# Decay sums of the gated delta rule: a transfer to all partitions and a GpSimd addition in place of TensorE products

### What does this kernel compute?

```python
gc = jnp.cumsum(g, axis=2)
gch = jnp.moveaxis(gc, 3, 2)
causal = jnp.tril(jnp.ones((C, C), dtype=bool))
strict = jnp.tril(jnp.ones((C, C), dtype=bool), -1)
decay = jnp.exp(jnp.where(causal, gch[..., :, None] - gch[..., None, :], -jnp.inf))
kb = k * beta[..., None]
lower = jnp.where(strict, jnp.einsum('bnihd,bnjhd->bnhij', kb, k) * decay, 0.0)
...
a_intra = jnp.einsum('bnihd,bnjhd->bnhij', q, k) * decay
```

### What does the change do?

The products of `decay_sums` are removed, and a head has 102 items of TensorE in place of 104. One product in the stage's beginning writes the running sums with chunk and head on the partitions; VectorE copies them to SBUF, and a transfer stores them in DRAM. For each head a transfer reads the head's 8 rows of 128 sums and writes them to all 128 partitions of `decay`; it waits until the head before has read `decay` for the last time. GpSimd adds the mask, behind its first tap of the head, and the exponentials then read and write `decay` in place.

```diff
-        ITEMS = 96 + 2 + 2 + 2 + 2
+        ITEMS = 96 + 2 + 2 + 2
...
+                def spread_sums(h):
+                    if h:
+                        sp.wait_ge(S["aT_ready"], 2 * h)
+                    sp.dma_start(decay, m.gc_scr[:, h:h + 1, :].rearrange("c o k -> o c k").to_broadcast([P, NC, P])
+                                 ).then_inc(S["sums_landed"], 16)
+
+                sp.wait_ge(S["sums_kept"], 1)
+                sp.dma_start(m.gc_scr.rearrange("c h k -> (c h) k"), X[0:64, :]).then_inc(S["sums_stored"], 16)
+                sp.wait_ge(S["sums_stored"], 16)
+                spread_sums(0)
                 for h in range(DNH):
                     if h + 2 < DNH:
                         load_chunk(sp, m, m.plan.index(("dn", h)) + 2)
...
                     if h >= 1:
                         sp.wait_ge(S["S_ready"], NC * h)
                         sp.dma_start(m.p_S[h - 1], S_[:, (h - 1) % 2, :]).then_inc(S_stored[(h - 1) % 2], 16)
+                    if h + 1 < DNH:
+                        spread_sums(h + 1)
                 sp.wait_ge(S["S_ready"], NC * DNH)
                 sp.dma_start(m.p_S[DNH - 1], S_[:, (DNH - 1) % 2, :]).then_inc(S_stored[1], 16)
                 for i in range(2):
...
                     pe.wait_ge(S["g_ready"], 1)
                     g = m.g_all[:, 0:NT, :].rearrange("p t h -> p (t h)")
                     nc.tensor.matmul(x[1][:, 0, 0:64], m.triu, g, start=True, stop=True)
+                    nc.tensor.matmul(x[1][0:64, 1, :], g, m.triu, start=True, stop=True)
                     nc.tensor.matmul(x[2][:, 0, 0:64], m.ones, g, start=True, stop=True).then_inc(S["gc_done"], 1)
 
                 beginnings = {0: turn_ba, 3: turn_conv, 6: gate_sums}
...
                     mm.then_inc(S["KK_done"], 1)
                     yield
 
-                def decay_sums(h):
-
-                    for u in range(2):
-                        nc.tensor.matmul(x[u], m.ident_b, bcast(m.mask_decay.unsqueeze(1), [P, 4, P]),
-                                         start=True, stop=False, skip_group_check=True)
-                        for c in range(4):
-                            mm = nc.tensor.matmul(x[u][:, c, :], bcast(m.g_all[:, 4 * u + c, h:h + 1], [P, P]), m.triu,
-                                                  start=False, stop=True, skip_group_check=True)
-                        mm.then_inc(S["R_done"], 1)
-                        yield
-
                 def turn_first(h, u):
 
                     pe.wait_ge(S["Tt_ready"], 2 * h + u + 1)
...
                             yield from project(h, part, j, weights)
                     yield from key_products(h, 0)
                     yield from square_sums(h, 0)
-                    yield from decay_sums(h)
                     for j in range(2):
                         yield from project(h, "v", j, weights)
                     yield from key_products(h, 1)
...
                 def exponentiate(h, u):
 
                     act.wait_ge(S["gates_ready"], 1)
-                    act.wait_ge(S["R_done"], 2 * h + u + 1)
-                    if h:
-                        act.wait_ge(S["aT_ready"], 2 * h)
+                    act.wait_ge(S["sums_masked"], h + 1)
                     for c in range(4 * u, 4 * u + 4):
-                        nc.scalar.activation(decay[:, c, :], x[u][:, c % 4, :], ACT.Exp,
+                        nc.scalar.activation(decay[:, c, :], decay[:, c, :], ACT.Exp,
                                              bias=neg_gc[:, c, h:h + 1]).then_inc(S["decay_ready"], 1)
 
                 def first_T(h):
...
                 dve.wait_ge(S["gc_done"], 1)
                 gc = x[1][:, 0, 0:64].rearrange("p (t h) -> p t h", h=DNH)
                 gt = x[2][:, 0, 0:64].rearrange("p (t h) -> p t h", h=DNH)
+                nc.vector.tensor_copy(X[0:64], x[1][0:64, 1, :]).then_inc(S["sums_kept"], 1)
                 step(nc.vector.tensor_copy(gcp, gc))
                 step(nc.vector.tensor_scalar(neg_gc, gc, -1.0, None, ALU.mult))
                 step(nc.vector.tensor_tensor(kd, gt, gcp, ALU.subtract))
...
                         pool.wait_ge(S["kv_ready"], 4 * h)
                     nc.gpsimd.tensor_tensor(root_nk, nk, plus_half, ALU.pow).then_inc(S["root_ready"], 1)
 
+                def mask_sums(h):
+
+                    pool.wait_ge(S["sums_landed"], 16 * (h + 1))
+                    nc.gpsimd.tensor_tensor(decay, decay, bcast(m.mask_decay.unsqueeze(1), [P, NC, P]), ALU.add
+                                            ).then_inc(S["sums_masked"], 1)
+
                 def masked(h, lev):
 
                     if lev == 0:
...
                     if h + 1 < DNH:
                         g = h + 1
                         tap0(g, "k")
+                        mask_sums(g)
                         tap0(g, "q")
                         root(g)
                         masked(g, 0)
...
     m.y_sample = out["y_sample"].rearrange("b t d -> (b t) d")
     m.w_e_gate, m.w_e_up, m.w_e_down = (a[n].rearrange("a e k n -> (a e) k n") for n in
                                         ("w_e_gate", "w_e_up", "w_e_down"))
+    m.gc_scr = nc.dram_tensor("gc_scratch", [NT, DNH, P], F32, kind="Internal").ap()
     m.h2_scr = nc.dram_tensor("h_scratch", [TOK, D], F32, kind="Internal").ap()
 
     ctx = ExitStack()
```

More of the change, by code:

```diff
@@ L965, in stage_deltanet @@
                        "evac_act ssq_done ssq_kept weight_ready root_ready tap0 conv_done silu_done squared "
-                       "R_done decay_ready KK_done U_ready QK_done kv_turned kv_ready "
+                       "decay_ready KK_done U_ready QK_done kv_turned kv_ready "
                        "aT_ready turned_T Tt_ready T_ready Us_ready M_done M_copied TMt_done blocks_ready "
@@ L970, in stage_deltanet @@
                        "tails_kept pool_step raw_zero tapped S_zero ba_zero ba_kept ba_turned rows_landed conv_turned "
-                       "conv_ready")
+                       "conv_ready sums_kept sums_stored sums_landed sums_masked")
         S_stored = [semaphore(nc, m, f"dn_S_stored{i}") for i in range(2)]
```

### What did one profiled run look like?

The page is one execution under the profiler, slowest core; times in us unless marked ns, Lnnn a source line. Parts: engine busy times, 40 slices in busy tenths (PEclk is TensorE's granted clock), DMA queues, the critical chain, the costliest instruction groups (busy, mean ns, idle before and its releaser), DMA issues. The chain is left out here.

```text
span 2864.9 us, 37486 instructions
## 1 busy us (share of the span) xinstructions
PE 2698.2 (94%) x15153; PEld 1821.4 (64%) x15153; DVE 943.1 (33%) x2004; ACT 557.3 (19%) x1309; POOL 395.1 (14%) x438
## 2 busy tenths in 40 slices
PE   6999999999899999999999889999997599999993
PEld 3555677667667777777777778888754344444441
DVE  4444344334334453344445241221123311111113
ACT  2122122212132232223222231111000011111110
POOL 3111211121221221112112100000000000000002
PEclk9999999999999999999999599999999699999997
DMA  6112211312101110111011356640211599999995
GB/s 242 38 37 81 87 45 53 92 53 78 49 5 27 32 32 1 32 32 31 1 32 32 121 180 213 215 151 23 89 68 36 221 421 423 421 424 413 411 408 210
DMA packets 162502, 398.08 MB, mean 139 GB/s; under 512 B 11579, under 2 KB 102971, under 8 KB 150019
## 3 DMA queue, kind: packets, MB, share of 16 engines
q1 hardware_dynamic: 147842, 361.14, 33.9%
q0 software_dynamic: 6176, 21.83, 2.0%
q10 hardware_dynamic: 8336, 13.03, 1.2%
HBM read 323.02 MB, written 73.14 MB: 138 GB/s over the span
## 5 line engine op out<-in xcount | busy, mean ns | idle before, releaser
L483 PE MATMUL at_p<-ring,hT 128*128 128x512 f32 x1152 | 539.2, 615 | 1.1 <-PEq L2846 1.1
L1064 PE MATMUL dn_p<-hT,ring 128*128 128x344 f32 x1536 | 476.0, 454 | 0.0
L483 PEld LDWEIGHTS at_p<-ring,hT 128*128 128x128 f32 x1152 | 304.1, 274 | 167.3 <-issue 90.8
L1064 PEld LDWEIGHTS dn_p<-hT,ring 128*128 128x128 f32 x1536 | 277.7, 190 | 116.5
L2015 PE MATMUL mx_prod<-hT,ring 128*128 128x256 f32 (+1 forms) x1024 | 232.8, 381 | 3.0 <-PEq L2846 3.0
L2015 PEld LDWEIGHTS mx_prod<-hT,ring 128*128 128x128 f32 x1024 | 194.4, 190 | 31.2 <-issue 3.1
L2015 PE MATMUL mx_prod<-oBT,ring 128*128 128x256 f32 (+1 forms) x512 | 118.2, 385 | 3.7 <-DMA ring<-in_w_out_b 3.7
L1677 POOL TENSOR_SCALAR ring<-ring,conv_w 128x1024 f32<-128x1024 f32 x24 | 68.3, 2847 | 364.2 <-ACT ring L1309 364.2
L2688 PE MATMUL ex_ps_g<-ring,ex_xT 128*128 128x512 f32 x256 | 115.0, 602 | 0.0
L2715 PE MATMUL ex_y_ps<-ring,ex_hidT 128*128 128x512 f32 x256 | 114.1, 599 | 0.0
L2701 PE MATMUL ex_ps_l<-ring,ex_xT 128*64 128x512 f32 x512 | 113.4, 595 | 0.0
(11 more groups left out here) (463 smaller groups left out, 3438.4 us busy)
## 6 DMA issues: line engine op xcount, KB each, us to landing
ring<-in_w_e_gate SPq DMA_DIRECT2D x32, 2048.0 KB, 13.6
ring<-in_w_e_up SPq DMA_DIRECT2D x32, 2048.0 KB, 15.6
ring<-in_w_e_down SPq DMA_DIRECT2D x32, 2048.0 KB, 17.3
y_scratch<-tails SPq DMA_DIRECT2D x16, 2048.0 KB, 8.4
ring<-in_w_in SPq DMA_DIRECT2D x13, 2048.0 KB, 14.4
ring<-in_w_in SPq DMA_DIRECT2D x32, 512.0 KB, 7.0
mx_w_a<-in_w_out_a SPq DMA_DIRECT2D x32, 256.0 KB, 2.7
y_scratch<-ex_y ACTq DMA_DIRECT2D x16, 512.0 KB, 11.3
```

Source lines behind the costliest of these rows:

```text
L483: mm = nc.tensor.matmul(bank, perm_tokens(m.hT, g, t, k), weights[:, k, :], start=(k == 0), stop=(k == KD - 1))
L1064: mm = nc.tensor.matmul(bankp[j][:, 0:C3], weights[:, k, WPOS[part], :], m.hT[:, k, j * C3:(j + 1) * C3], start=(k == 0), stop=(k == KD - 1))
```

### What were the times without the change?

| | us |
|---|---|
| time, median of 3 runs (2871.08 to 2873.15) | 2871.8 |
| the profiled execution's own time | 2866.65 |
| its span in the profile | 2864.9 |
| TensorE matmul busy | 2698.2 (94%) |
| TensorE weight load busy | 1821.4 (64%) |
| VectorE busy | 943.1 (33%) |
| ScalarE busy | 557.3 (19%) |
| GpSimd busy | 395.1 (14%) |

### Faster or slower?

The kernel needs nearly the same time, 0.5% more.

The kernel became slower: 2884.6 us, the median of 7 runs (2882.8 to 2890.7), against 2871.8 us before (7 runs beside them, 2866.8 to 2878.1). The ratio is 1.005, with a 95% interval of 1.0037 to 1.0062. The forecast was 2856 us.

What follows compares the result with a forecast made beforehand. TensorE was taken to bound the steady DeltaNet heads: 8 x 2.2 = 17.8 us gained, less some 2 us for the first head's chain and smaller waits, gave 2856 us, from 2849 to 2868 in 8 of 10 cases.

Steps and rivals of the forecast that it cites:

- The step that failed: Each head's 512 KB transfer to all partitions goes well ahead of use, when the transfer queue is little occupied; no cost.
- What the change takes off TensorE: Two mask products and sixteen passes of decay sums per DeltaNet head: 2.2 us a head, 17.8 us for eight.
- the first head's new chain: Copy, store, spread and addition before the first head's exponentials: some 2 us allowed for it and for smaller waits.
- The addition on GpSimd: One 128x1024 addition a head, about 2.7 us, beside VectorE's k taps; a delay of about 1.1 us is hidden.
- The strongest way to the other side: GpSimd's addition takes 5.4 us, VectorE's taps wait: TensorE loses 4.3 us a head, about 2889 us; slower by over 0.2%: 0.11.
- whatever comes off TensorE moves all behind it forward: In steady DeltaNet heads TensorE's projections show no idle before them, recurrence interleaved, so 2.2 us removed a head is gained.

### Why was the prediction wrong?

**The main cause.** The new transfer is slow, and while it runs TensorE's code comes late. For each head 512 KB go to 128 partitions from eight rows of 512 B that lie 4 KB apart in DRAM. That took 8.2 us and was issued in the levels of the triangular inverse, where TensorE runs through short products and uses code fastest (a packet of code every 3.7 to 5.8 us before the change, against one in 18 to 32 us elsewhere in the stage). TensorE stood still for up to 3.8 us with nothing of the program to wait for, 13.0 us in all against 3.4 before (11.1 of the 13.0 in four stalls beside the transfer), and behind three of the stalls it ran at the lower clock. Each stall ended 1.3 to 1.5 us after a code packet had landed. Sending the transfer later, in the recurrence, gave 2860.8 us (0.9964 of the time before beside it); keeping a head's rows together in DRAM, so that it lands in 3.7 us, gave 2866.7 us (0.9969); and the transfer alone, added to the kernel before, made that 2892.3 us, 20.1 us slower. The change as it stands took 2884.6 us against 2871.8.

**The step that failed.** The prediction said that the transfer goes "well ahead of the use, when the transfer queue has little else to do", and gave it no term in the sum. It is true that no one waited for its data in a steady head. But the queue with nothing else to do was that of the data. Code is on the profile's list of what the same 16 transfer engines move: a code packet, which took 0.9 to 1.6 us in this stage before, took 3.4 us in the middle of this transfer and began 8 us after the one before it, where the levels had one every 3.7 to 5.8 us before. With the transfer alone a code packet began in each of seven heads only 0.1 to 0.5 us before the transfer's end, up to 11 us after the one before it. So the term that was put at nothing was worth 20 us or more: 20.1 us with the transfer alone added to the kernel before, and 24 us between the change and the change with its transfer sent later. The page of before has these packets on it, a queue of instructions with 107 packets and 0.3% of the engines' time: small as a share, which hides that TensorE stands still when one is late.

The Trainium skill (Runtime: NRT & Kernel Launch, Instruction fetch mechanics) says that engines stream their code in blocks of 16 KiB over a transfer queue of their own, and that the cost of crossing a block is mostly hidden. The size agrees with the packets here; that the cost is hidden does not hold beside the slow transfer, with 11.1 us of standing. The Trainium skill (DMA: Bandwidth & Descriptors, Queues, rings and completion order) says that each transfer engine takes turns between its queues packet by packet; whether a packet of the profile is a packet in that sense no run here shows, and turns alone do not bound the delay: two code packets of the changed kernel, of 2.1 and 3.4 us, lay amid the transfer, and in the other five heads the next one began only 0.3 to 1.4 us before its end.

**What the change takes off TensorE: right.** Forecast were 2.2 us a head (2.22, which gives the 17.8 for eight); from a head's first key products to its second ones the time fell from 15.84 to 13.71 us, 2.1 us. The 2 us allowed for the first head's new chain did not show: there the same way fell from 16.81 to 14.84 us (with the rows kept together only to 16.39 us).

**The addition on GpSimd: right.** Forecast were about 2.7 us, hidden. It took 2.0 us, and VectorE's tap beside it 3.14 us in place of 1.28; in a steady head the taps ended at 1117.74 us and the SiLU that needs them began at 1118.29 us, behind a step of the recurrence that ScalarE began at 1118.02 us. The Trainium skill (SBUF — State Buffer, Terms) says that VectorE and GpSimd hold their shared port exclusively, for a whole instruction; the 3.14 us measured are close to 3.28, the sum of 1.28 and 2.00 us, and agree with it.

**The strongest way to the other side: its time was near, its mechanism was not at work.** It named a struggle of GpSimd and VectorE and 2889 us. The runs with the transfer later or its rows together keep that struggle (VectorE's taps take 1461 and 1462 ns in the mean there, 1462 in the change and 1280 before), and both are faster than before.

**The gain would have been smaller than forecast even so.** The prediction took it that whatever comes off TensorE moves all behind it forward. With the transfer sent later the seven heads took 678.0 us in place of 685.2, 7.2 us less, not 7 x 2.2 = 15.4 (the whole kernel's medians lie 11.4 us apart). A part is a new wait: TensorE reaches the second square sums 0.3 us before VectorE has the lower triangles, seven times, and the way from the second key products to the levels is 26.58 us in place of 26.02. Seven times 2.13 less 0.56 is 11.0 us. In three of the seven heads the granted clock fell right behind that wait, as the first line has it beside a head where it did not (stretches of 10 us of the kernel with the transfer later):

```profile
1026.00:1036.00 10.00, 9.71 (x45) 6.93 (x44) 4.26 (x12) 2.54 (x6) 4.25 (x3) 0.83 0.00 0
...
1122.00:1132.00 10.00, 9.71 (x52) 7.13 (x51) 4.26 (x12) 4.36 (x8) 2.41 (x2) 1.00 0.01 2
```

At 0.83 over 10 us each costs 1.7 us, 5.1 us for three, and 11.0 less 5.1 is 5.9 us, near the 7.2 measured. Before the change the clock was 1.00 in the mean from 820 to 1560 us. Four other heads have the same wait and keep the clock, so what decides is not shown; with the rows kept together it is again three of seven. Outside these heads the profiles of before and after differ by another 7.1 us (18.0 in span less 10.9 in the heads), partly at the lower clock in the last attention products, which come ahead of all that was changed. That part need not come from the change: near 775 us the clock is low for 6.8 us before and for 13.7 us after, and in the four profiles of the kernel before with an added transfer it is 6.8 us once and 13.7 us three times.

### What carries over to other kernels?

A transfer that nobody waits for is not free: it can delay the code of an engine that runs short instructions. Look in the trace for waits put down to issue, in the middle of equal instructions, and see whether they end just behind a code packet; a late packet is not a loss by itself (with the transfer alone gaps of 8.4 us cost nothing, gaps of 10 us and more did). Place long transfers beside long instructions, where code is used slowly: the same slow transfer cost nothing that shows in the recurrence. Lay out what is replicated to all partitions so that one reader's bytes lie together: the same 512 KB landed in 3.7 us in place of 8.2.

### What did the runs show of the hardware?

- The same 512 KB to 128 partitions landed in 4.1 us from rows of each partition's own, in 3.8 us from one row of 4 KB read by all, in 3.9 us from that row in pieces of 512 B (into a tile with 16 bytes between them), and in 8.2 us from eight rows of 512 B that lie 4 KB apart, read by all.
- A transfer of 4 us at that place cost nothing that can be measured (ratios 1.0001, 1.0004 and 0.9995); one of 8 us cost 20.1 us over seven heads, 2.9 us a head, but not evenly: 5 to 8 us in three heads and under 1 us in the others.
- In eight profiles all 19 waits of TensorE at issue of over 0.9 us (800 to 1580 us) end 1.3 to 1.5 us after the end of a packet of 16 KB of code. With the slow transfer alone the code packet came 0.1 to 0.5 us before the transfer's end in seven heads of seven, and three of them lost 2.4 to 4.5 us.
- After a standstill of 3.8 us TensorE's granted clock was 0.66 in the mean over the 20 us from 980 us, so the standstill and the clock together made that head 105.4 us long, where an undisturbed one was 96.1 us.
